# A diffusion block on eight cores: one block fewer, weight loads in another block, and border pixels kept in DRAM

### What does this kernel compute?

```python
h_lat = modulate(x, norm1_g[l], sh1, sc1)
z_f, z_x, z_y, z_g = split_in(h_lat @ w_in[l])
hf, hb = lru_scans(z_x, *lru_p, h0_lat)
x = x + g1 * merge_mixers(z_f, z_y, z_g, hf + hb, w_fourier[l], w_lru_out[l], w_o[l])
x = x + g2 * conv_ffn(modulate(x, norm2_g[l], sh2, sc2), rows,
                      ffn_w_up[l], ffn_conv_w[l], ffn_conv_b[l], ffn_w_down[l])
return rms_norm(x, final_g)

def conv_ffn(h, rows, w_up, conv_w, conv_b, w_down):
    u = (h @ w_up).reshape(b, rows, n // rows, 2 * D_FF)
    u = dwconv2d(u, conv_w, conv_b).reshape(b, n, 2 * D_FF)     # 3x3, "SAME"
    gate, val = jnp.split(u, 2, axis=-1)
    return (jax.nn.gelu(gate) * val) @ w_down
```

### What does the change do?

Four loads move from the first block to the start of the normalisation block, still issued by GpSimd. The merge and the ConvFFN become one block: what the block's end made sure of is now waited for one by one, by each engine ahead of its first use of a tile that shares memory with the merge (`merge_left`). In its first half, each ConvFFN step writes the border row of U to a DRAM tensor `keep_s` (two DMAs); the later half loads it into U (two DMAs) and has no ninth product. A plane of U and UT has one element more.

```diff
+    keep_s = nc.dram_tensor("keep_s", [22, 128, 2, 2, 32], BF16, kind="Internal").ap()
-    h2_s = nc.dram_tensor("h2_s", [128, 8, 2112], BF16, kind="Internal").ap()
+    h2_s = nc.dram_tensor("h2_s", [128, 8, 2048], BF16, kind="Internal").ap()
@@ pool_mod, moved to the head of pool_a
-        e.dma_start(out=WAF[:], in_=win_v[:, :, 0:512]).then_inc(*inc("waf", 16))
-        e.dma_start(out=WAX[:], in_=win_v[:, :, 512:1536]).then_inc(*inc("wax", 16))
-        e.dma_start(out=GA[:], in_=ga_d).then_inc(*inc("gates", 16))
-        e.dma_start(out=GX[:], in_=gx_d).then_inc(*inc("gates", 16))
@@ pool_b
         for n in range(32):
             store(n)
-            if n == 18:
-                q.wait_ge("b_ev", 32)
-                e.dma_start(out=h2_s[:, :, 2048:2112], in_=HAL[:]).then_inc(*inc("hal", 16))
             if n >= 21 and n % 4 == 1:
                 later_rows(n // 4 - 1)
+            if n == 28:
+                q.wait_ge("b_mm", 2 * NSTEP)
+                e.dma_start(out=FCQ[:], in_=fcq_d).then_inc(*inc("taps", 16))
+                e.memset(U[:], 0.0).then_inc(*inc("u_pad"))
         later_rows(7)
+
+    def merge_left(q):
+        q.wait_ge("b_tr", 64)
+        q.wait_ge("b_ev", 64)
+        q.wait_ge("b_x1", 64)
+        q.wait_ge("b_xs", 32)
         for i in range(6):
             q.wait_ge(f"x1st{i}", 64 * len(range(i, 32, 6)))
         for i in range(2):
             q.wait_ge(f"hst{i}", 128)
-    stage(pe_b, act_b, dve_b, pool_b, sp_b)
-    PL = 17 * 33
+    PL = 17 * 33 + 1
+    def u_parts(s):
+        return 9 if s < 22 else 8
     def u_use(s, k):
-        return 9 * s + k
+        return 9 * s + k if s < 22 else 9 * 22 + 8 * (s - 22) + k
@@ u_evict
         q.wait_ge("u_dma", 256 * s)
+        q.wait_ge("u_keep", 32 * min(s, 22))
@@ sp_g, turn_u
-            for k in range(9):
+            for k in range(u_parts(s)):
                 u_done(q, u_use(s, k))
+            if s >= 22:
+                q.wait_ge("u_back", 32 * (s - 21))
             q.wait_ge("v_mm", 8 * (s - 1))
+            if s == 0:
+                merge_left(q)
...
             for g in range(4):
                 for p in range(4):
                     e.dma_start(out=UT[s % 2][32 * p:32 * p + 32, :, g, :], in_=U[32 * g:32 * g + 32, :, p, :]).then_inc(*inc("u_dma", 16))
+            if s < 22:
+                for cp in range(2):
+                    e.dma_start(out=keep_s[s][:, :, cp], in_=U[:, :, 1 - cp, 33 * 16 + cp:33 * 16 + cp + 32]).then_inc(*inc("u_keep", 16))
+
+        def turn_back(s):
+            q.wait_ge("u_keep", 32 * 22)
+            q.wait_ge("u_dma", 256 * s)
+            q.wait_ge("u_pad", 2)
+            for cp in range(2):
+                e.dma_start(out=U[:, :, 1 - cp, cp:cp + 32], in_=keep_s[s - 22][:, :, cp]).then_inc(*inc("u_back", 16))
@@ sp_g, steps
+                if s == 22:
+                    turn_back(s)
                 turn_u(s)
+                if 22 <= s < 43:
+                    turn_back(s + 1)
@@ pe_g, up
-            for k in range(9):
+            for k in range(u_parts(s)):
...
+                if s == 0:
+                    q.wait_ge("b_gt", 2 * 2 * 32)
+                    q.wait_ge("b_ev", 2 * 17)
@@ pe_g, conv
             q.wait_ge("u_dma", 256 * (s + 1))
+            if s == 0:
+                q.wait_ge("b_og", 64)
+                q.wait_ge("b_ev", 64)
@@ pool_g
-        e.dma_start(out=FCQ[:], in_=fcq_d).then_inc(*inc("taps", 16))
-        e.memset(U[:], 0.0).then_inc(*inc("u_pad"))
         q.wait_ge("taps", 16)
+        q.wait_ge("b_og", 64)
+    stage(then(pe_b, pe_g), then(act_b, act_g), then(dve_b, dve_g), then(pool_b, pool_g), then(sp_b, sp_g))
```

More of the change, by code:

```diff
@@ L189, in build_program @@
     need("mw0 mw1 wax waf mwl wlx wly wlf0 wlf1 wlr0 wlr1 gates cv_w3 cv_wu cv_wd taps "
-         "x1st0 x1st1 x1st2 x1st3 x1st4 x1st5 hst0 hst1 hal xr0 xr1 xr2 xr3 xr4 os0 os1 os2 os3 os4", soft=True)
+         "x1st0 x1st1 x1st2 x1st3 x1st4 x1st5 hst0 hst1 xr0 xr1 xr2 xr3 xr4 os0 os1 os2 os3 os4", soft=True)
     need("consts zxpad ctx xa0 xa1 zf_st0 zf_st1 zf_st2")
@@ L489, in pool_a @@
         e = q.e
+        e.dma_start(out=WAF[:], in_=win_v[:, :, 0:512]).then_inc(*inc("waf", 16))
+        e.dma_start(out=WAX[:], in_=win_v[:, :, 512:1536]).then_inc(*inc("wax", 16))
+        e.dma_start(out=GA[:], in_=ga_d).then_inc(*inc("gates", 16))
+        e.dma_start(out=GX[:], in_=gx_d).then_inc(*inc("gates", 16))
         e.memset(ZXC[:], 0.0).then_inc(*inc("zxc0"))
@@ L1184, in build_program @@
     HST = [al(f"HST{i}", [128, 8, 4, 128], BF16) for i in range(2)]
-    HAL = al("HAL", [128, 8, 64], BF16)
     x_q = x_d.rearrange("(q p) d -> q p d", p=128)
@@ L1299, in rows @@
                         dst = HST[n // 4 % 2][:, kc].rearrange("p (r c) (i j) -> p i r c j", r=2, i=4)[:, n % 4]
-                    if n == 15:
-                        e.activation(out=HAL[:, kc, :].rearrange("p (c j) -> p c j", c=2), in_=pairs[:, 1], func=AF.Identity, bias=bc, scale=sc)
                     if n == 16:
@@ L1374, in pool_b @@
             q.wait_ge(f"hst{i}", 128)
-        q.wait_ge("hal", 16)
-    stage(pe_b, act_b, dve_b, pool_b, sp_b)
-    over("rows_in wo_in yb1 rb0 rb1 gg0 gg1 gg2 gg3 xq0 xq1 xq2 xq3 xq4 xq5 "
-         "b_mm b_gt b_mg b_omm b_og b_x1 b_sum b_rms b_rcp b_xs b_tr b_ev")
-    PL = 17 * 33
+    PL = 17 * 33 + 1
     RGP = 4
-    need("h2_in w4 w5 w6 w7 u_pad u_mm u_act u_dve u_dma v_dg v_mm v_gelu v_p d_mm d_og d_x1 o_sum o_rms o_rcp o_out")
+    need("h2_in w4 w5 w6 w7 u_pad u_keep u_back u_mm u_act u_dve u_dma v_dg v_mm v_gelu v_p d_mm d_og d_x1 o_sum o_rms o_rcp o_out")
     need("p_dma0 p_dma1", soft=True)
@@ L1441, in u_evict @@
             rp, cp = ch // 2, ch % 2
-            dst = U[:, wi, 2 * (1 - rp) + 1 - cp, :].rearrange("p (i j) -> p i j", j=33)[:, rp:rp + 16, cp:cp + 32]
+            dst = U[:, wi, 2 * (1 - rp) + 1 - cp, 0:17 * 33].rearrange("p (i j) -> p i j", j=33)[:, rp:rp + 16, cp:cp + 32]
             return copy(dst, bank[:].rearrange("p (i j) -> p i j", j=32))
-        r = 16 if half == 0 else 0
-        pr = 1 if half == 0 else 0
         for cp in range(2):
-            dst = U[:, :, 2 * pr + 1 - cp, 33 * r + cp:33 * r + cp + 32]
+            dst = U[:, :, 3 - cp, 33 * 16 + cp:33 * 16 + cp + 32]
             ins = copy(dst, bank[:, 0:128].rearrange("p (w c j) -> p w c j", w=2, c=2)[:, :, cp, :])
@@ L1462, in build_program @@
         for i_ in range(22):
-            place(("up", half_, i_ // 2, i_ % 2), i_ % 4, ("u_mm", u_use(22 * half_ + 2 * (i_ // 2) + 1, 8) + 1))
+            place(("up", half_, i_ // 2, i_ % 2), i_ % 4, ("u_mm", u_use(22 * half_ + 2 * (i_ // 2) + 2, 0)))
         for i_ in range(48):
@@ L1511, in sp_g @@
                             up_panel(half, c // 2 + 1, wi)
+                if s == 22:
+                    turn_back(s)
                 turn_u(s)
+                if 22 <= s < 43:
+                    turn_back(s + 1)
             for g in range(4):
                 down_panel(half, 0, g)
-            q.wait_ge("u_mm", u_use(22 * half + 21, 8) + 1)
+            q.wait_ge("u_mm", u_use(22 * half + 22, 0))
             for u in range(8):
@@ L1519, in sp_g @@
                 if half == 0:
-                    e.dma_start(out=H2[:, u, :], in_=h2_s[:, u, :]).then_inc(*inc("h2_in", 16))
+                    merge_left(q)
+                    e.dma_start(out=H2[:, u, 0:2048], in_=h2_s[:, u, :]).then_inc(*inc("h2_in", 16))
     def pe_g(q):
@@ L1556, in conv @@
                     q.wait_ge("v_gelu" if wi == 0 else "v_p", n + 1)
-                    ut = UT[s % 2][:, wi, g, :].rearrange("p (i j) -> p i j", j=33)
+                    ut = UT[s % 2][:, wi, g, 0:17 * 33].rearrange("p (i j) -> p i j", j=33)
                     for nb in range(4):
@@ L1569, in down @@
             if u == 0:
-                for k in range(9):
+                for k in range(u_parts(22 * half + 21)):
                     u_done(q, u_use(22 * half + 21, k))
@@ L1765, in pool_g, with then, both @@
             q.wait_ge(f"os{i}", 64 * len([t for t in range(32) if t % 5 == i]))
-    stage(pe_g, act_g, dve_g, pool_g, sp_g)
+    def then(first, second):
+        def both(q):
+            first(q)
+            second(q)
+        return both
+    stage(then(pe_b, pe_g), then(act_b, act_g), then(dve_b, dve_g), then(pool_b, pool_g), then(sp_b, sp_g))
     return nc
```

### Where does the old version spend its time?

How to read it: one execution, slowest core, us unless ns; L and a number is a source line. 1 busy time by engine, 2 the same in 40 slices (tenths; PEclk the granted TensorE clock), 3 DMA queues, 4 the chain that set the end, 5 groups by cost and what they waited for, 6 DMA issues and landing times. The chain is left out here.

```text
span 2669.1 us, 37294 instructions; the slowest of 8 cores (2650.6 to 2669.1 us)
## 1 busy us (share of the span) xinstructions
PE 2316.7 (87%) x11736; PEld 1083.0 (41%) x11736; DVE 1326.5 (50%) x1785; ACT 1164.4 (44%) x1951; POOL 967.5 (36%) x1241
## 2 busy tenths in 40 slices
PE   0685589989899947999979999998998999999896
PEld 0442334434344423555434444443443444444342
DVE  0675658878888774777712222222432222222233
ACT  0764878878888871445522222221112222222111
POOL 0000022211222100222337777665215777776322
PEclk9897899999999978999979999999999999999998
DMA  9435299999765359888723443436873434433784
GB/s 176 138 127 175 80 161 153 165 144 155 129 122 110 91 103 291 261 268 279 220 69 96 109 110 93 108 95 191 275 236 103 113 100 105 110 92 92 223 279 130
DMA packets 285902, 405.62 MB, mean 152 GB/s; under 512 B 72048, under 2 KB 197872, under 8 KB 285456
## 3 DMA queue, kind: packets, MB, share of 16 engines
q1 hardware_dynamic: 188800, 277.28, 35.5%
q0 software_dynamic: 96912, 125.97, 24.4%
HBM read 285.23 MB, written 114.96 MB: 150 GB/s over the span
## 5 line engine op out<-in xcount | busy, mean ns | idle before, releaser
L1544 PE MATMUL ps<-H,rgn 128*128 128x512 bf16 (+1 forms) x3520 | 643.4, 344 | 29.0 <-DVE U L1649 15.7
L1544 PEld LDWEIGHTS ps<-H,rgn 128*128 128x128 bf16 x3520 | 302.2, 98 | 379.5 <-issue 43.8
L1709 POOL TENSOR_TENSOR DG<-I,FCQ 128x2048 bf16<-128x2048 bf16 x88 | 318.6, 3622 | 302.8 <-PE ps L1561 297.5
L1649 DVE CAST U<-ps 128x512 bf16<-128x512 f32 (+1 forms) x220 | 127.7, 598 | 508.8 <-PE ps L1544 350.3
L1719 POOL DMA_DIRECT2D PB<-P x704 | 345.8, 499 | 13.7 <-DVE P L1690 8.0
L1608 ACT ACTIVATE U<-ps 128x512 bf16<-128x512 f32 (+1 forms) x220 | 110.6, 525 | 545.7 <-PE ps L1544 354.1
L1561 PE MATMUL ps<-UT,DG 128*128 128x512 bf16 x1408 | 324.8, 388 | 12.0 <-DMA UT<-U 11.7
L1690 DVE SCALAR_TENSOR_TENSOR P<-ps,FBQ,GTG 128x512 bf16<-128x512 f32 x176 | 132.1, 751 | 220.0 <-PE ps L1561 209.2
L1561 PEld LDWEIGHTS ps<-UT,DG 128*128 128x128 bf16 x1408 | 134.3, 98 | 182.3 <-issue 19.3
L1636 ACT ACTIVATE GTG<-ps,FBQ 128x512 f32<-128x512 f32 x176 | 120.8, 687 | 190.8 <-DVE P L1690 135.1
L1355 POOL DMA_DIRECT2D x_s<-XQ x128 | 66.9, 539 | 332.7 <-DVE XQ L1338 331.1
(11 more groups left out here) (176 smaller groups left out, 3395.1 us busy)
## 6 DMA issues: line engine op xcount, KB each, us to landing
UT<-U SPq DMA_DIRECT2D x704, 70.1 KB, 2.1
gate_s<-GR SPq DMA_DIRECT2D x128, 256.0 KB, 6.1
GG<-gate_s SPq DMA_DIRECT2D x64, 512.0 KB, 5.1
rgn<-wu_s SPq DMA_DIRECT2D x44, 512.0 KB, 5.0
PB<-P POOLq DMA_DIRECT2D x704, 32.0 KB, 2.0
rgn<-wd_s SPq DMA_DIRECT2D x40, 512.0 KB, 5.9
wdh<-wd_s SPq DMA_DIRECT2D x40, 512.0 KB, 5.8
XA<-x SPq DMA_DIRECT2D x8, 2048.0 KB, 10.0
```

Of the source, the lines that this page charges most:

```text
L1544: ins = e.matmul(o, lhsT=w[:, kc, (c % 2) * 128:(c % 2) * 128 + 128], rhs=rhs, start=kc == 0, stop=kc == 7)
L1649: return e.tensor_copy(out=dst, in_=src)
L1709: e.tensor_tensor(out=DG[d % 3][:], in0=I32[:].unsqueeze(1).broadcast_to([128, 64, 32]), in1=FCQ[:, 2 * (s % 22) + wi, :].unsqueeze(2).bro ...
```

### How long did it take before?

| | |
|---|---|
| time, three runs | 2728.71 us median, 2686.9 to 2977.21 us |
| profiled execution, its own time | 2670.64 us |
| its span, slowest core | 2669.1 us (cores 2650.6 to 2669.1 us) |
| mean granted TensorE clock of that core | 0.961 |
| busy: PE, DVE, ACT, POOL | 87%, 50%, 44%, 36% |
| busy PE in windows of 100 us within the ConvFFN steps | 99.47 to 100.00 us |
| busy PE in 1340 to 1360 us, where the ConvFFN begins | 9.61 us of 20, granted clock 0.59 |

### What was expected?

The prediction took TensorE to bound the kernel once the ConvFFN runs, at a step of about 21.4 us. From 2687 us, -18 - 11.5 - 10 + 11 = -28.5 us gave about 2658 us, range 2622 to 2708 us.

### What happened to the run time?

New time over old: 0.9945, so faster.

The changed kernel takes 2679.45 us (median of 7 runs, 2664.51 to 2916.05); the kernel before takes 2696.22 us (median of 7, 2686.9 to 3012.95). The ratio is 0.9945, 95% interval 0.9919 to 0.997: 14.8 us faster, worked out as 0.0055 x 2696, with 8 to 22 us as the interval. (The highest times of both kernels come from executions in which a die ran at a lower clock; the ratio leaves those out.) Forecast was a gain of 28.5 us and a time of 2658 us.

A forecast was written before the change was run, and what follows sets the result against it.

The forecast's parts named there:

- The start: Normalisation block: starts near 47 us, 24 us earlier; sharing DMA engines gives 6 us back, so 18 us gained.
- The gap between the blocks: Merge to ConvFFN: TensorE idles 11.48 us; in one block the up-projection follows the last transposes, 11.5 us gained.
- The first half: Early ConvFFN steps: evictions wait for two more DMAs, exceeding 1.05 us slack by 0.5 us; 21 steps lose 11 us.
- The later half: Later ConvFFN steps: without the border product, about 0.48 us between two evictions, 22 steps gain about 10 us.
- The strongest way to slower: ConvFFN keep transfers hold U 5 us longer in 21 steps: 105 us, about 2763 us; slower by over 2%: 0.08.

### Why was the prediction right in its direction and twice too large?

The change makes the kernel 14.8 us faster, ratio 0.9945 (0.9919 to 0.997), where 28.5 us were forecast; the time, 2679.45 us, lies within the forecast range of 2622 to 2708 us. The main cause of the gain is that two waits at block ends are gone, and the main cause of its small size is the new wait for the keep transfers in every step of the first half. In the traces the five stretches that the change touches give -15.8 (start) - 11.8 (block end) + 5.3 (merge's tail) + 15.8 (first half) - 6.7 (later half) = -13.2 us, near the timed 14.8 us.

What failed is the sizing of the sum's terms. Between -28.5 and -13.2 us lie 15.3 us: 5.3 for the clearing of U, which was put at nothing; 4.8 for the first half's loss, put at 11 us where 15.8 were measured; 3.3 for the later half's gain, put at 10 where 6.7 were measured; 2.2 for the start; and 0.3 the other way for the gap between the blocks. The forecast time, 2658 us, was besides counted from the lowest of three times, 2687 us, some 9 us under the median of 2696.22 us.

**The start: 18 us forecast, 15.8 us measured.** The forecast was that the normalisation block starts near 47 us in place of 71 and gives 6 us back to the shared DMA engines. On core 0 it starts at 44.19 us (ScalarE's table load; 70.58 us before), 26.4 us earlier, and keeps 16.5 us of that at its end, so some 10 us go back. The x tiles, 2 MB each, took 16.0 us to land for 8.3 us before, and ScalarE waited 8.1 us for them. Another 1.7 us went where GpSimd clears ZXC just when VectorE scales its first tile: 2.45 us for 0.75. The kernel before with the four loads alone moved was 19 us faster (13 to 25 us).

**The gap between the blocks: right in itself, 11.5 us forecast and 11.8 us measured, but not complete.** What was overlooked is what moved with it. The clearing of U went from after the merge into its last tiles, where VectorE is on the path. The tail from the last WR product to the last transpose went from 31.6 to 36.9 us on the mean. With the clearing and the FCQ load moved behind VectorE's last scaling, the tail was 31.6 us again and the kernel 20 us faster than before. The forecast did not count the moved clearing (3.86 us on GpSimd) at all.

The Trainium skill, "SBUF — State Buffer", section "Who interferes with whom", states that `tensor_scalar` on VectorE can enter a mode that takes the port pair it shares with GpSimd, and that whoever issues first has the pair for the whole instruction while the other fully blocks. The trace agrees: the scaling began 0.80 us after GpSimd's clearing, took 3.64 us in place of 0.753 and ended 0.56 us after it. TensorE's granted clock in the 10 us windows from 1290 and 1300 us of core 0 was 0.86 and 0.80, for 1.00 in the kernel before; it fell after TensorE had stood still for 4 us. With the late clearing the long scaling and the longer tail are both gone, so the clearing is the cause and the clock follows.

**The first half: the mechanism was right, the term mis-sized, 11 us forecast and 15.8 us measured.** The forecast was that the evictions wait for two more transfers, that TensorE has 1.05 us of slack, and that the wait exceeds it by 0.5 us in each of 21 steps. For a step in the midst of the half that is nearly what came: 19 like steps lost 0.60 us each on the mean of eight cores (0.55 in the median, 21.40 to 21.95 us), 11.4 us in all. That it came so near was luck, as two errors cancel. The forecast's numbers put the evictions 1.55 us later, and they came 1.10 us later (6.59 for 5.49 us after the up-projection began, medians). And the slack was 0.56 us, not 1.05: the step it was read from, 5.23 us, is a short one, and TensorE starts 0.25 us after the eviction's end (1487.27 us, after an eviction from 1486.42 that takes 0.60), so that 5.49 + 0.60 + 0.25 = 6.34 us stand against 6.9. What the forecast lacked is the two ends of the half: the first two steps lost 2.2 us, and 2.2 us more were lost between the start of the last step and the first down product. With the two transfers still issued, but waited for only ahead of the third eviction, the stretch fell from 509.3 to 495.5 us and the kernel took 2667.58 us, ratio 0.9892. So the cost was the place of the wait. The first two evictions write planes of U that the keep transfers do not read.

**The later half: right in kind, 10 us forecast and 6.7 us measured.** The forecast took the border product's price from the distance of two evictions, 0.48 us, and took it as won whole. The price was right: the median of a like step on eight cores went from 21.40 to 20.94 us, 0.46 us. The step's other path was overlooked. The 16 transfers from U to UT start when the step's last eviction has ended. That was the short one of the border pixels (0.36 us); now it is one of 512 columns (0.69 us), and the transfers start 1.15 us after the first product of the convolution in place of 0.74 us (medians). The evictions of the next step, which wait for them, begin 5.99 us after the up-projection began, in place of 5.66 (medians), and in some steps TensorE now waits for them: in the 19 like steps of the mean core it waited 2.7 us for evictions, where it had waited 1.1 us. Rows of core 0, first of the kernel before, then of the changed one (product of the convolution, last eviction, transfers):

```profile
2191.05 7.29 PE L1561 MATMUL ps<-UT,DG 128*128 128x512 bf16 x32
2191.32 0.36 DVE L1649 CAST U<-ps 128x64 bf16<-128x64 f32 x2 [1.50 <-PE ps L1544]
2191.81 8.36 SPq L1500 DMA_DIRECT2D UT<-U  x13
```

```profile
2171.66 7.29 PE L1589 MATMUL ps<-UT,DG 128*128 128x512 bf16 x32
2171.93 0.69 DVE L1679 CAST U<-ps 128x512 bf16<-128x512 f32 x1 [2.76 <-PE ps L1569]
2172.81 10.29 SPq L1507 DMA_DIRECT2D UT<-U  x16
```

The mean step shows the loss: it went from 21.52 to 21.16 us, 0.37 us less where the median has 0.46. That the later start makes the waits is read from these rows; no run tested it. Loading the border back costs nothing that shows: nobody waits for it.

**The strongest way to slower: wrong.** It had the small pieces of the keep transfers hold U 5 us longer than estimated. The second keep transfer had been issued by 1485.01 us and the evictions began at 1486.42 us, 1.4 us later.

**The kept border as a whole** cost 15.8 us in the first half and won 6.7 in the later. Without it the kernel took 2667.25 us, ratio 0.9897 (0.9853 to 0.9941): faster than the changed one by 8.6 us in the traces' stretches and by some 13 us by the ratios, whose intervals overlap.

**What stays open.** The recurrent stage, which the change does not touch, took 620.8 to 622.6 us in all five profiles with the loads moved and 616.0 us in the one profile of the kernel before. Most of that is likely no loss: the eight cores' mean span in that profile, 2660.9 us, is 10 us under that of nine other executions of the same kernel (2667.8 to 2673.1 us), so the profile caught a short execution. A second profile of the kernel before, which would show its usual recurrent stage, was not made. Why the first two steps and the end of the first half lose 4.4 us also stays open; 2.4 us of it is gone with the keep wait ahead of the third eviction alone.

### What carries over to other kernels?

When a tile gets a new reader, make each writer wait for it only where the two touch the same part: here the first writers of a step waited for readers of another plane, and moving the wait two evictions back won back nearly all of it. When a block end is taken away, list what its engines did right behind it; work that moves ahead of it, even on an idle engine, now runs beside the path. When a product is taken out of a step, look at what else in the step started from its end: here the last eviction became a longer one, the transfers behind it started 0.41 us later, and part of the product's 0.46 us was lost in waits. And read a slack from the median of many like steps, on every core, not from one row.

### What did the runs show of the hardware that was not expected?

- A clearing of 128 x 4496 bf16 on GpSimd (3.88 us) stretched a VectorE scaling of 128 x 1024 f32 from 0.753 to 3.64 us; the clearing of 128 x 2080 (1.88 us) stretched one that began with it to 2.45 us. VectorE's reciprocal of 128 x 1, started during the first clearing, took its usual 0.16 us, and the f32 sum of XQ and GT, during which the clearing began, 0.69 us. The kernel before has one such case too: beside a GpSimd cast of 1.89 us (kUB from kU) a scaling of XS took 2.40 us in place of 0.75.
- The block that issued software DMAs from GpSimd ended only when these had landed: GX landed 64.9 us after its issue and the next block began at 71.25 us (core 1 of the kernel before); with no load left in it but the two of MW, the next began at 44 us.
